# Moving the f32-to-bf16 casts of two expert matrices between the stages of a transformer-layer kernel

### What does this kernel compute?

```python
def _peer(h, w_query, sub_keys, expert_u, expert_v):
    q = (h @ w_query).reshape(B, S, PEER_HEADS, 2, PEER_KEY_DIM)
    sc = jnp.einsum('bshpk,hpnk->bshpn', q, sub_keys).astype(jnp.float32)
    v1, i1 = lax.top_k(sc[..., 0, :], PEER_TOPK)
    v2, i2 = lax.top_k(sc[..., 1, :], PEER_TOPK)
    ...
    def block(args):
        xt, it, gt = args
        u = expert_u[it]
        act = jax.nn.gelu(jnp.einsum('td,tkd->tk', xt, u))
        return jnp.einsum('tk,tkd->td', gt * act, expert_v[it])
```

### What was edited?

The twelve casts of the cross-attention (`pool_c`) are gone. A cast is now a piece of 128 rows, a quarter of one before, 128 pieces in all: pieces 0 to 63 are the first matrix, 64 to 127 the second. Eighty pieces are issued beside the mixer, six to a block, spread by the block's projections. Sixteen are issued in the selection of group 0, four after each tile's top-k, and 32 in the first dense quarter, one every third slot. The loads of `vb` wait for the pieces that they read in the first round.

```diff
-        def cast_rows(k):
-            src, dst, j = (uT_d, ub_d, k // 2) if k % 2 == 0 else (ev_d, vb_d, k // 2)
-            pool.dma_start(out=dst[j * 512:(j + 1) * 512, :], in_=src[j * 512:(j + 1) * 512, :]).then_inc(S["cast%d" % (k % 2)], 16)
+        def cast_piece(q):
+            name = "castu" if q < 64 or (q >= 96 and q % 8 < 4) else "castv"
+            src, dst, j = (uT_d, ub_d, q) if q < 64 else (ev_d, vb_d, q - 64)
+            pool.dma_start(out=dst[j * 128:(j + 1) * 128, :], in_=src[j * 128:(j + 1) * 128, :]).then_inc(S[name], 16)
+        def late_cast(eng, R):
+            name, base = ("castu", 1024) if R % 2 == 0 else ("castv", 512)
+            eng.wait_ge(S[name], base + 64 * (R // 2 - 3))
...
-                        for _ in range(1 + b % 2):
-                            if done < 20:
-                                cast_rows(done)
-                                done += 1
+                        for j in range(4):
+                            if j:
+                                pool.wait_ge(S["P"], 4 * (b - 1) + j)
+                            for _ in range(2 - j % 2):
+                                if done < 80:
+                                    cast_piece(done)
+                                    done += 1
...
-                def pool_c():
-                    for t in range(12):
-                        if t >= 1:
-                            pool.wait_ge(S["cS"], t)
-                        cast_rows(20 + t)
...
                     def load_v(R):
                         if R >= 2:
                             sp.wait_ge(S["dn"], 8 * (R - 1))
+                        if R == 0:
+                            late_cast(sp, 7)
+                        if 8 <= R < 16:
+                            late_cast(sp, R)
                         sp.dma_start(out=vt[R % 2][:], in_=vb_v[R % 16]).then_inc(S["vt%d" % (R % 2)], 16)
...
-                    sp.wait_ge(S["cast0"], 256)
-                    sp.wait_ge(S["cast1"], 256)
+                    sp.wait_ge(S["castu"], 1024)
...
                     for s in range(NS):
+                        if s >= SEL0 and (s - SEL0) % NSEL == NSEL - 1 and (s - SEL0) // NSEL < 4:
+                            t = (s - SEL0) // NSEL
+                            pool.wait_ge(S["tix"], t + 1)
+                            for k in range(4):
+                                cast_piece(80 + 4 * t + k)
                         step(0, s)
                     for n in range(N + 14):
                         g, r = divmod(n, NS)
+                        if n < 96 and n % 3 == 0:
+                            if n % 12 == 0:
+                                late_cast(pool, 6 + n // 12)
+                            pool.wait_ge(S["up"], n + 1)
+                            cast_piece(96 + n // 3)
```

More of the change, by code:

```diff
@@ L109, in build @@
         S = Sems(nc, es, """C G P SS a2 aSS aa ab_in add aea aed agst ah apj arb arl asq axT bE bO bS bT bTa bTd bY bYe bnm bnr bri byb bys c1e c2e
-            c3e cE cL cO cPn cS cT1 cT2 cT3 cX cast0 cast1 chs0 chs1 cin0 cin1 cin2 cin3 cin4 cin5 cnm cr1 cr2 cri cst0
+            c3e cE cL cO cPn cS cT1 cT2 cT3 cX castu castv chs0 chs1 cin0 cin1 cin2 cin3 cin4 cin5 cnm cr1 cr2 cri cst0
             cst1 cst2 cst3 cst4 cst5 cst_in cx1 cx2 cx_s2 cxs dg dn ev fch fo gF_in gbd_in gd ge gfin_in gt0 gt1 gw gxe
@@ L1298, in stage_c @@
                 sp_c()
-                pool_c()
                 pe_c()
```

### What does the profiler show before the change?

How to read it: one execution, slowest core, us unless ns; L and a number is a source line. 1 busy time by engine, 2 the same in 40 slices (tenths; PEclk the granted TensorE clock), 3 DMA queues, 4 the chain that set the end, 5 groups by cost and what they waited for, 6 DMA issues and landing times.

```text
span 3592.1 us, 53209 instructions; the slowest of 8 cores (3569.0 to 3592.1 us)
## 1 busy us (share of the span) xinstructions
PE 2886.9 (80%) x15310; PEld 1397.4 (39%) x15600; DVE 2270.1 (63%) x6400; ACT 1379.8 (38%) x2383; POOL 78.7 (2%) x151
## 2 busy tenths in 40 slices
PE   3968777675546532379999999999999999999999
PEld 1433333332223210244445544445544445544444
DVE  3333777778223359977779847779757789633333
ACT  1315677776223321342225532325433225431112
POOL 0000000000000000000000000000000000000000
PEclk7988888887778875569999999999999999999999
DMA  8763999892889540144456765556774458665553
GB/s 159 129 135 77 117 118 124 119 123 82 119 173 136 115 151 1 71 166 159 164 175 223 256 237 176 171 176 222 253 242 159 152 169 279 245 230 186 198 200 124
DMA packets 189320, 584.57 MB, mean 163 GB/s; under 512 B 26736, under 2 KB 98672, under 8 KB 177648
## 3 DMA queue, kind: packets, MB, share of 16 engines
q1 hardware_dynamic: 166448, 383.92, 32.3%
q0 software_dynamic: 22592, 197.24, 29.1%
HBM read 591.71 MB, written 165.68 MB: 211 GB/s over the span
## 4 chain that ended last, share of the span: by engine, by line
PE 62%; DVE 14%; DMA 10%; issue 8%; ACT 4%; another core or an unknown queue 2%; DVEq 1%; ACTq 0%; SPq 0%; POOL 0%; POOLq 0%
PE ps_pO L198 22%; PE ps_pA L198 21%; PE ps_bpr L198 4%; PE ps_apr L198 4%; DMA hh_d<-sb_chT 3%; PE ps_pX L198 2%; PE ps_pX L1501 2%; DVE sb_eq L1728 1%; DMA sb_cxt<-xown 1%; DMA sb_xT<-xTo 1%; DMA sb_xT<-xTp 1%; PE ps_cpO L198 1%; DVE sb_eq L1725 1%; DVE sb_rig L1758 1%
## 5 line engine op out<-in xcount | busy, mean ns | idle before, releaser
L198 PE MATMUL ps_pO<-sb_vt,sb_gw 128*128 128x512 bf16 x3992 | 966.3, 382 | 32.1 <-DVE sb_gw L1811 14.8
L198 PE MATMUL ps_pA<-sb_hf,sb_ut 128*128 128x512 bf16 x4008 | 964.0, 381 | 7.1 <-ACT sb_ge L1583 2.2
L1583 ACT ACTIVATE sb_ge<-ps_pA 128x512 bf16<-128x512 f32 x512 | 305.7, 597 | 1178.0 <-PE ps_pA L198 1100.9
L198 PEld LDWEIGHTS ps_pO<-sb_vt,sb_gw 128*128 128x128 bf16 x4096 | 397.2, 98 | 493.2 <-issue 42.6
L198 PEld LDWEIGHTS ps_pA<-sb_hf,sb_ut 128*128 128x128 bf16 x4096 | 398.4, 98 | 468.7 <-issue 13.2
L1794 DVE TENSOR_TENSOR sb_acc<-ps_pO,sb_acc 128x512 f32<-128x512 f32 x512 | 354.1, 692 | 280.7 <-PE ps_pO L198 260.0
L1811 DVE TENSOR_TENSOR sb_gw<-sb_ge,sb_wsl 128x512 bf16<-128x512 bf16 x512 | 216.7, 423 | 347.0 <-ACT sb_ge L1583 301.0
L1574 ACT ACTIVATE sb_Wst<-ps_pX 128x512 bf16<-128x512 f32 x512 | 274.1, 597 | 119.5 <-PE ps_pX L1501 119.5
L1501 PE MATMUL ps_pX<-sb_rig,sb_ohj 128*128 128x128 bf16 x2048 | 181.5, 241 | 48.0 <-DVE sb_rig L1761 47.6
L1501 PEld LDWEIGHTS ps_pX<-sb_rig,sb_ohj 128*128 128x128 bf16 x2048 | 151.5, 108 | 108.1 <-issue 62.8
L1758 DVE TENSOR_TENSOR sb_rig<-sb_iota,sb_sl 128x2048 bf16<-128x2048 bf16 x128 | 157.4, 1229 | 1.6 <-ACT sb_sl L1562 1.6
(11 more groups left out here) (227 smaller groups left out, 3308.0 us busy)
## 6 DMA issues: line engine op xcount, KB each, us to landing
sb_ut<-ub SPq DMA_DIRECT2D x256, 512.0 KB, 4.6
sb_vt<-vb SPq DMA_DIRECT2D x64, 2048.0 KB, 9.9
wd_d<-sb_Wst POOLq DMA_DIRECT2D x32, 2048.0 KB, 8.9
sb_wsl<-wd_d SPq DMA_DIRECT2D x64, 1024.0 KB, 8.5
ub<-uT POOLq DMA_DIRECT2D x16, 2048.0 KB, 30.6
vb<-ev POOLq DMA_DIRECT2D x16, 2048.0 KB, 30.5
sb_xT<-xTp POOLq DMA_DIRECT2D x12, 1024.0 KB, 13.1
sb_cxt<-xown SPq DMA_DIRECT2D x16, 512.0 KB, 6.3
```

The lines of the kernel that those rows point to most:

```text
L198: m = pe.matmul(out_ap, lhsT=l, rhs=r, start=(i == 0), stop=(i == n - 1))
L1583: act.activation(out=ge[n % 2][:], in_=pA[n % 3][:], func=AF.Gelu_apprx_tanh).then_inc(S["ge"], 1)
```

### What were the times without the change?

| what | value |
|---|---|
| time, median of 3 runs | 3603.54 us (3600.32 to 3855.66) |
| span of the profiled execution, slowest core (6) | 3592.1 us (cores 3569.0 to 3592.1) |
| busy share | PE 80%, DVE 63%, ACT 38%, POOL 2% |
| cross-attention | the chain waits for its first x tile at 912.05 us; its first scores (S) are at 1001.76 us, its last at 1260.98 us; h is stored at 1289.8 us |
| DMA share and TensorE's granted clock, 960 to 1020 us | 1.02, 0.79 |
| the same, 1200 to 1260 us | 0.26, 0.94 |
| the same, 1400 to 1500 us (selection of group 0) | 0.05, 0.52; DVE busy 93.53 of 100 us |
| the same, 1700 to 1800 us (dense) | 0.52, 1.00; PE busy 97.86 of 100 us |
| DMA issues from 360 to 800 us | 17 casts and 12 loads of xT |

### What happened to the run time?

New time over old: 0.9685, so faster.

The changed kernel is faster: the ratio of its times to those of the kernel before is 0.9685, 95% interval [0.9649, 0.9722]. Its undisturbed executions took 3492.16 and 3494.32 us, against 3600.32, 3603.54 and 3615.4 us before; executions in which the cores of one die ran at a lower clock are left out of this. The profiled execution took 3494.32 us, with a span of 3492.1 us on the slowest core (now core 7), against 3592.1 us (core 6): 100.0 us less.

The account below looks back on a forecast made before the run. Transfers held up by casts were taken to bound the cross-attention, VectorE the first selection's end; 3603.5 - 116 + 15 gave about 3502 us. Likeliest was 3500 us, 8 times in 10 between 3462 and 3555, with 0.78 for over 2% faster.

Parts of the forecast that it names:

- The size of the gain there: Cross-attention without its twelve casts: 58 us off the score steps and 58 us off the time before them, about 116 us.
- The steps between the scores: Cross-attention: 15 steps from first to last scores, 259 us, would take 201 us at 13.4 us each, 58 us less.
- the lead-in: Cross-attention before the first scores: 90 us since 912 us would become 32 us, x there after about 8 us.
- The tail of 29 us: End of the cross-attention, after the last scores: predicted to stay at 29 us.
- Beside the projection nothing much moves: Mixer's projection: as many bytes are cast, and a block takes about 35 us with or without a transfer on the chain.
- the selection has room: First selection: DMA share 0.05 from 1400 to 1500 us and VectorE sets its end, so it can take casts.
- The cost in the first dense quarter: First dense quarter: 32 pieces each delay a first-matrix load by some 6 us, mostly hidden; 15 us of TensorE stalls allowed.
- the forecast bound of 0.54 + 0.51 = 1.05: First dense quarter's DMA share: 0.54 already used, plus at most 0.51 (192 us) for 32 pieces at most 6 us each.
- The way to the other side: First dense quarter: loads starve behind each of 32 pieces, some 4 us each; gain gone, 3615 us; no separate chance given.

### Why the prediction came out right, and which of its terms were off

**The main cause.** The kernel got faster because twelve casts of 2 MB no longer run beside the cross-attention. They held the 16 DMA engines for 205 us (54.2% of 378 us); with the stage's own transfers it was 294 us in all, while its compute needs about 238 us; so as long as casts ran the stage went at the pace of the DMA engines (share 0.93 from 912 to 1200 us), and the chain stood 46 us for the first tile of x and 47 and 46 us for two stores of h. Behind the last cast the compute engines were left with work that they could have done meanwhile, which is why the stage took 378 us and not 294. With the casts taken out and put nowhere, all else as before, h was ready at 1135 to 1150 us instead of 1268 to 1290 us, the same as in the changed kernel, and the time was 3458 us (ratio 0.9621 [0.9566, 0.9676]). The changed kernel's ratio, 0.9685 [0.9649, 0.9722], is this gain less what the pieces cost in their new place: without the 32 pieces of the first dense quarter it took 3452 and 3460 us.

**What bounds the cross-attention.** The prediction said: the engines wait for transfers that casts hold up. That holds: with the casts back in the stage, as 48 pieces, the waits of 32 to 39 us were back and h was ready at 1220 to 1240 us.

**The size of the gain there: forecast 116 us, measured 140.3 us on the slowest cores and 135.5 us in the mean.** The steps between the scores were priced well: 259 us for 15 steps became 196 us, forecast 201. The term that failed is the lead-in. I put the first scores 32 us after 912 us, counting about 8 us for the first tile of x ahead of everything; they came 11.8 us after it, at 923.79 us. The output projection that runs first doesn't need x, which VectorE adds afterwards, so with the queue free the load is hidden behind it. The tail of 29 us stayed (29.8 us).

**"Beside the projection nothing much moves", and the selection has room.** Both hold. The mixer's end moved by 0.5 us although its casts are now pieces. In the selection the slowest core takes 298.6 us up to the last store of weights, for 295.4 us before; with the same sixteen pieces but without the later ones it was 295.8 us on that core.

**The cost in the first dense quarter: forecast 15 us, measured 34.5 us on the slowest core and 18 us in the mean of the cores.** The DMA work was overpriced, the stalls underpriced. A piece was bounded by 6 us of all 16 engines; 48 of them beside the cross-attention took 205 us, 4.3 us each, and the quarter's DMA share rose to 0.82 and not to the forecast bound of 0.54 + 0.51 = 1.05. But I looked at one transfer alone, the load of the first matrix with its lead of four slots (about 15 us), and gave it 6 us of delay behind a piece. The start of the quarter has no lead: the last store of weights and the first load of them stand on the chain, and beside the first two pieces they took 9.6 and 15.1 us instead of 6.5 and 5.9, and the matmuls behind them started 15.5 us later. After that most loads of the first matrix were hidden, as forecast (median 5.9 us), but three took 18 to 30 us, more than their lead, and cost 16.6 us of TensorE. With the 32 pieces taken out both are gone: 6.6 and 5.9 us at the start (core 5), no wait for such a load, and 799.9 us for selection and quarter in the mean of cores 4 to 7, as in the kernel before.

**The way to the other side** was that the dense loads starve behind each piece, at 4 us for each of 32. It didn't happen: 34.5 us over 32 pieces is 1.1 us each. With the late pieces as whole casts of 2 MB in the same places, a load issued 3 us behind a cast of 20.6 us did take 19.5 us, so a queue held up for the length of a cast is a true picture in the quarter too. What the risk left out is the lead: TensorE stood 5.3 us at most at a time, and the mean of selection and quarter grew by 12 us (830.2 for 817.9 us), nine of them at the quarter's start.

**The total.** The forecast was 101 us off and 3500 us; the profiled spans fell by 100.0 us and the undisturbed executions took 3492 and 3494 us. That the sum came so close is luck, two errors against each other: 24 us too little gain, and 20 us too little cost. 5.8 us more after the first quarter have no explanation here. In the mean of the cores the spans fell by 111.7 us, 135.5 us less before the load of h, 18.4 us more up to the end of the quarter and 5.4 us more after it; the slowest core is the one on which the pieces cost most.

### What carries over to other kernels?

Add up what the DMA engines have to do in a stage and compare it with what its compute needs, here 294 us with 238 us. When the first is larger, background transfers are worth moving to a stage with room. The gain can be more than the difference: here it was 140 us for 56, because the casts also held up the stage's own small transfers, so that the compute engines stood while casts ran and caught up alone afterwards. The same casts as pieces, spread over the whole stage, filled that gap in part and brought some 50 us, but the kernel still took 3551 us. In the stage that takes them up, look first for transfers on the chain without a buffer in hand, such as the first store and load at a stage's start, and keep background work out of their way. A share of the DMA engines near 0.8 is not free for a TensorE-bound loop: the quarter of some 490 us grew by 18 us in the mean of the cores with its start, and by 34.5 us on the slowest, which sets the time. The median of a load says little there; look at the slowest loads and compare them with their lead.

### What did the runs show of the hardware?

- A casting DMA from DRAM to DRAM that reads 4 MB and writes 2 MB held 16 DMA engines for 205 / 12 = 17 us; as four DMAs of a quarter it held them for 4 x 4.3 = 17 us. Cutting it up cost nothing and saved nothing in DMA time.
- When the engines had more to do than the stage lasts, transfers of the sync engine's queue waited nearly as long beside pieces of 0.5 MB written (a 0.5 MB tile of x took 31.7 us in the median, the long waits were 32 to 39 us) as beside casts of 2 MB (46 to 47 us for the three longest). The Trainium skill, "DMA: Bandwidth & Descriptors", section "Issuing engines are not separate DMA queues", says that DMAs run on the same 16 engines and interleave, whichever engine started them. The trace agrees: the same load takes 4.9 us once GpSimd's casts are gone.
- The same page of the Trainium skill, in "Queues, rings and completion order", says that a DMA engine takes turns between its queues by packet. The rows fit a small share for the sync queue: 25.17 MB of casts were 960 packets (26 KB each), or 1536 as pieces (16 KB each), beside 21680 packets for 25.69 MB (1.2 KB each) on the sync queue. In the dense quarter too, a load of 0.5 MB issued 3 us behind a whole cast landed 2 us after it (19.5 us, where 4.5 is the median without casts). No run here changed the packet size alone, so this stays an argument.
